# A hybrid decoder layer on one core: regrouped input blocks, a norm in one product, stores on two queues, and pooled products in split operands

## The chip, the core and the metric

The kernel runs on one core of a Trainium2 chip. The metric is the device time of one execution in microseconds (us). TensorE multiplies, VectorE and ScalarE copy, round and scale, GpSimd does side work, and SyncE (SP) and ScalarE issue the transfers from and to HBM. In the rows the engines are PE, DVE, ACT, POOL and SP.

## The reference

One layer works on 256 prompt tokens and 8 x 8 sample tokens, 320 columns in all, of width 2048:

```python
h = rms_norm(x, norm1)
u, q, f, i, g = split(h @ w_in)                      # 1024 columns each, 5120 in all
pool_out = (mean over windows 2/4/8/16 of u - u) @ w_pool[g] * pool_scale
o, S = hgrn2_recurrence(silu(q), 1 - forget, i, log(forget), S0)    # 8 heads of 128
o = rms_norm(o) * hg_norm * silu(g)
x = x + concat(pool_out, o) @ w_o
h2 = rms_norm(x, norm2)
x = x + (silu(h2 @ w_gate) * (h2 @ w_up)) @ w_down   # inner width 5632
y = rms_norm(x, norm_f)
```

Further outputs are the last 15 pooling rows of each sequence (for a sample: the last 7 of its cache and its 8 new ones) and the recurrent states. Everything is float32.

## The kernel before

Tokens are the 320 columns of every product, and features lie on the partitions. A float32 product is made of three passes: each operand is split into a rounded high part (ScalarE, `w_hi`, `a_hi`) and the rest (VectorE, `w_lo`, `a_lo`), and TensorE adds high x high, high x low and low x high (lines 416 to 418). A *unit* is 128 output columns: sixteen tiles of 128 input features (eleven for `w_down`) by three passes, in two halves. SP loads one weight block a unit into one of two raw buffers, and each of the two engines splits it half by half, so that TensorE finds the next unit ready. The order on each engine is written out by hand, with semaphores between them.

The first two units are special (lines 459 to 498). x is loaded in four column blocks ("quarters") of four tiles, in three row groups each (two of the prompt, one of the samples), and the first weights in four blocks beside them, from the queues of SP and ScalarE. TensorE warms up with `keep_busy`, then for each tile transposes x in three products into a PSUM bank, three tiles ahead; ScalarE makes `a_hi` of it, VectorE `a_lo`, both engines in turn keep a copy for the residual (`x_res`), and six products follow. The raw blocks are split in between by `first_piece`. ScalarE also squares x for the first norm, whose scale reaches the columns through a diagonal (`diagonals`), three broadcast products (`to_all`, called by `rms_first` after tile 3 of the fourth unit) and a copy on VectorE (`rms_row`).

Units 2 to 7 give the rest of the pooled channels u. For each of four groups GpSimd sums windows, VectorE makes `pooled` (`pool_means`), and `pool_product` (line 533) multiplies it by `w_pool`, unsplit, between two units. `tail_copy`, `pool_states` and `state_copy` turn the last 15 rows of all sequences and store them.

Then come eight heads of four units each in a loop (line 683). `rec_scores` stands at the end of a head's last unit: transposes of k and v, then many small score products, and right behind it the loop's turn. The output projection, the second norm (`rms_second` sums columns, `rms_second_all` broadcasts) and four FFN blocks in loops follow. In the last down projection each finished column tile is scaled (`y_part`), turned back by three transposes (`y_tiles`, line 763) between two units and copied to `yt` (`y_copy`). At the end stand column sums of the squares (lines 779 to 784), a square root, one Newton step in four operations (lines 1256 to 1259), the scaling of `yt` in six pieces by VectorE and ScalarE, and their stores.

## Time and profile before

| | us |
|---|---|
| median of three runs | 1422.78 (1422.42 to 1422.89) |
| the profiled execution | 1423.26 |
| its span, first to last instruction | 1421.5 |
| TensorE busy | 1400.6 |
| VectorE busy | 777.9 |
| ScalarE busy | 569.5 |
| GpSimd busy | 220.7 |

The span is what the rows cover; the rest of the execution's time lies around it. A busy TensorE is not TensorE at its peak, since products are pipelined: their records overlap, and the pace is the distance between the starts of two. The granted clock (PEclk) is a share of full speed, 0.994 in the mean. "issue" as the end of a wait means that the profile shows nothing that the engine waited for.

### The profile page before, as it was taken

What the parts mean: (1) busy time and instruction counts of PE and PEld (TensorE: products, weight loads), DVE (VectorE), ACT (ScalarE), POOL (GpSimd) and SP (SyncE); (2) the same over time, 40 slices, a digit from 0 to 9 for tenths busy, and PEclk for the clock granted to TensorE, in tenths of its full rate; (3) what the DMA queues carried; (4) which work ended last, traced back from release to release, by engine and by line L of the source; (5) the groups of instructions that cost most, each with busy time, mean ns of one, the idle gap of its engine ahead of it and who ended that gap; (6) DMA issues with size and microseconds to landing.
All of it is one profiled execution on the core that took longest, in us unless ns stands there. A gap on an engine that the chain in (4) does not pass through costs nothing.

```text
span 1421.5 us, 28076 instructions
## 1 busy us (share of the span) xinstructions
PE 1400.6 (99%) x10256; PEld 1386.4 (98%) x10256; DVE 777.9 (55%) x1202; ACT 569.5 (40%) x924; POOL 220.7 (16%) x329
## 2 busy tenths in 40 slices
PE   8999999999999999999999999999999999999996
PEld 6999999999999999999999999999999999999996
DVE  5668888887755544444444444444444444444443
ACT  5545555555533333333333333333333333333343
POOL 0255555555322100000000000000000000000131
PEclk9999999999999999999999999999999999999998
DMA  8545565555555555545655555565554565554453
GB/s 237 167 135 156 161 168 160 149 149 153 161 148 148 148 148 148 148 130 145 172 146 148 148 138 143 148 166 158 143 157 119 151 175 153 149 148 138 123 142 115
DMA packets 408217, 214.50 MB, mean 151 GB/s; under 512 B 4205, under 2 KB 405821, under 8 KB 408124
## 3 DMA queue, kind: packets, MB, share of 16 engines
q1 hardware_dynamic: 388775, 202.01, 52.1%
q10 hardware_dynamic: 19413, 12.10, 2.9%
q8 instruction: 18, 0.29, 0.1%
q14 instruction: 11, 0.09, 0.0%
HBM read 206.20 MB, written 7.89 MB: 151 GB/s over the span
## 4 chain that ended last, share of the span: by engine, by line
PE 98%; DMA 1%; issue 0%; DVE 0%; ACTq 0%; DVEq 0%; ACT 0%
PE bank L416 31%; PE bank L418 30%; PE bank L417 30%; DMA xt<-in_x_sample 1%; PE bank L533 1%; PE bank L657 0%; PE bank L492 0%; PE bank L763 0%; PE bank L493 0%; PE bank L494 0%; PE bank L699 0%; PE bank L632 0%; PE bank L701 0%; PE bank L700 0%; PE bank L590 0%
## 5 line engine op out<-in xcount | busy, mean ns | idle before, releaser
L416 PE MATMUL bank<-a_hi,w_hi 128*128 128x320 f32 x2016 | 626.4, 311 | 2.8 <-issue 2.8
L418 PE MATMUL bank<-a_hi,w_lo 128*128 128x320 f32 x2016 | 623.0, 309 | 0.0
L417 PE MATMUL bank<-a_lo,w_hi 128*128 128x320 f32 x2016 | 622.8, 309 | 0.0
L1170 DVE TENSOR_TENSOR w_lo<-w_raw,w_hi 128x1024 fp32r<-128x1024 f32 (+1 forms) x412 | 459.0, 1154 | 133.9 <-ACT w_hi L807 132.6
L807 ACT ACTIVATE w_hi<-w_raw 128x1024 fp32r<-128x1024 f32 (+1 forms) x412 | 383.5, 968 | 159.4 <-PE bank L418 138.3
L416 PEld LDWEIGHTS bank<-a_hi,w_hi 128*128 128x128 f32 x2016 | 378.5, 188 | 4.2 <-issue 3.4
L417 PEld LDWEIGHTS bank<-a_lo,w_hi 128*128 128x128 f32 x2016 | 378.5, 188 | 0.7
L418 PEld LDWEIGHTS bank<-a_hi,w_lo 128*128 128x128 f32 x2016 | 378.4, 188 | 0.0
L416 PE MATMUL bank<-h_hi,w_hi 128*128 128x320 f32 x704 | 218.5, 310 | 0.0
L418 PE MATMUL bank<-h_hi,w_lo 128*128 128x320 f32 x704 | 217.4, 309 | 0.0
L417 PE MATMUL bank<-h_lo,w_hi 128*128 128x320 f32 x704 | 217.3, 309 | 0.0
L1741 POOL TENSOR_TENSOR sq<-x 128x320 f32<-128x320 f32 x15 | 10.8, 721 | 903.0 <-DVE x L1590 903.0
L417 PEld LDWEIGHTS bank<-h_lo,w_hi 128*128 128x128 f32 x704 | 132.3, 188 | 0.0
L416 PEld LDWEIGHTS bank<-h_hi,w_hi 128*128 128x128 f32 x704 | 132.3, 188 | 0.0
L418 PEld LDWEIGHTS bank<-h_hi,w_lo 128*128 128x128 f32 x704 | 132.3, 188 | 0.0
L1068 ACT ACTIVATE h_hi<-hid 128x320 f32 (+1 forms) x44 | 20.8, 472 | 238.2 <-DVE hid L1558 238.2
L1064 ACT ACTIVATE sg<-zg 128x320 f32<-128x320 f32 x44 | 20.8, 473 | 176.1 <-DVE zg L1179 176.1
L1592 DVE TENSOR_TENSOR x_res<-x_res,bank 128x320 f32 (+1 forms) x48 | 23.4, 488 | 121.0 <-PE bank L418 121.0
L1179 DVE TENSOR_TENSOR zu<-bank,rms_bc 128x320 f32<-128x320 f32 x44 | 21.6, 492 | 120.1 <-PE bank L418 120.1
L1179 DVE TENSOR_TENSOR zg<-bank,rms_bc 128x320 f32<-128x320 f32 x44 | 21.6, 492 | 85.0 <-PE bank L418 85.0
L1698 POOL TENSOR_TENSOR kp<-kp,t 128x64 f32<-128x64 f32 x96 | 42.7, 464 | 4.2
L1190 DVE TENSOR_TENSOR h_lo<-hid,h_hi 128x320 f32 (+1 forms) x44 | 21.7, 492 | 32.1 <-ACT h_hi L1068 32.1
(262 smaller groups left out, 1214.4 us busy)
## 6 DMA issues: line engine op xcount, KB each, us to landing
w_raw<-in_w_gate SPq DMA_DIRECT2D x44, 1024.0 KB, 5.6
w_raw<-in_w_up SPq DMA_DIRECT2D x44, 1024.0 KB, 5.6
w_raw<-in_w_down SPq DMA_DIRECT2D x64, 704.0 KB, 4.8
w_raw<-in_w_in SPq DMA_DIRECT2D x38, 1024.0 KB, 5.8
w_raw<-in_w_o SPq DMA_DIRECT2D x16, 1024.0 KB, 6.1
s<-in_state_hgrn ACTq DMA_DIRECT2D x8, 512.0 KB, 4.3
out<-sn ACTq DMA_DIRECT2D x8, 512.0 KB, 5.3
xt<-in_x_prompt SPq DMA_DIRECT2D x6, 256.0 KB, 9.0
```

The lines of the kernel that those rows point to most:

```text
L416: pe.matmul(out, whi[:, par_, cols], r_hi, start=(k == 0), stop=False)
L417: pe.matmul(out, whi[:, par_, cols], r_lo, start=False, stop=False)
L418: last = pe.matmul(out, wlo[:, par_, cols], r_hi, start=False, stop=(k == last_k))
L533: last = pe.matmul(bk[:, 0:N], wp[:, g, kc, ct * P:(ct + 1) * P], pooled[:, kc, :], start=(kc == 0), stop=(kc == 1))
L807: act.activation(whi[:, par_, k0 * P:k1 * P], raw[:, par_, k0 * P:k1 * P], ACT.Copy)\
L1064: act.activation(sg[:, :], zg[:, :], ACT.Silu).then_inc(gate_act, 1)
L1068: act.activation(h_hi[:, j, :], hid[:, :], ACT.Copy).then_inc(hid_hi, 1)
L1170: dve.tensor_tensor(wlo[:, par_, cols], raw[:, par_, cols], whi[:, par_, cols].bitcast(F32), SUB)\
L1179: return dve.tensor_tensor(out, zb[par_][:, 0:N], rbc[:, :], MUL)
L1190: return dve.tensor_tensor(out_lo, src, out_hi.bitcast(F32), SUB)
L1592: dve.tensor_tensor(x1[:, j, :], x1[:, j, :], zb[par_][:, 0:N], ADD).then_inc(unit_read, 1)
L1698: last = pool.tensor_tensor(firsts, firsts, tl[l][:, c * m:(c + 1) * m, 2:3].to_broadcast([P, m, 2 ** l]), MUL)
```

## The change

- Front: the four blocks become five, of 2, 2, 4, 4 and 4 tiles. ScalarE's queue loads x of the prompt's second half and of the samples for the first two blocks; all else is SP's, from block 2 on with w ahead of x. TensorE transposes two tiles ahead of the first products and each next tile behind a tile's products, not ahead of them. `keep_busy` runs once instead of four times before it. The residual copies are VectorE's for tile 0 and the odd tiles, behind `a_lo`, the last two later; ScalarE's for the other even tiles. The square of the prompt's second half moves behind the tiles, and the first norm's broadcast from tile 3 to tile 6 of the fourth unit.
- Pooled products of groups 0 to 2 are made in three passes of split operands; `pooled_round` (ScalarE) and `pooled_rest` (VectorE) split both.
- Only the 8 new rows of each sample are turned and stored; the 7 old ones are copied from HBM to HBM by SP between two weight loads.
- The transposes of v in `rec_scores` move behind the score products.
- The second norm: one product of a matrix of ones with the summed squares gives the sum in all partitions at once, and root, reciprocal and Newton step run on all 320 columns.
- A Newton step takes three operations.
- The samples' outputs of two column tiles are turned together, so that they lie in all 128 partitions; they are stored in two halves, one on each queue. The early sums of the final norm move between the halves of the last unit, and the last down loop is partly written out.

```diff
+        CHUNKS = ((0, 2), (2, 4), (4, 8), (8, 12), (12, 16))
+        BEHIND = (1, 3, 7, 11)
+        X_ACT = tuple(range(2, KD, 2))
+        X_DVE = (0,) + tuple(range(1, KD, 2))
-        Y_DVE = ((0, slice(0, 512)), (0, slice(512, 1024)), (2, slice(0, D)), (1, slice(0, 1024)))
+        Y_DVE = ((0, slice(0, 512)), (0, slice(512, 1024)), (2, slice(0, HD)), (1, slice(0, 1024)))
...
@@ sync
-            for quarter in range(4):
-                load_x(sp, quarter, 0)
-                if quarter >= 2:
-                    load_x(sp, quarter, 1)
-                if quarter != 1:
-                    first_weights(sp, quarter)
+            for chunk in range(5):
+                if chunk >= 2:
+                    first_weights(sp, chunk)
+                load_x(sp, chunk, 0)
+                if chunk >= 2:
+                    load_x(sp, chunk, 1)
+                    load_x(sp, chunk, 2)
+                else:
+                    first_weights(sp, chunk)
...
+            sp.dma_start(pool_sample[0, :, 0:CACHE - TS, :], cache_pool[0, :, TS:CACHE, :]).then_inc(out_done, 16)
...
@@ tensor
-            keep_busy(4)
+            keep_busy(1)
-            for k in range(AHEAD):
+            for k in range(2):
                 x_transposes(k)
             for k in range(KD):
-                if k + AHEAD < KD:
-                    x_transposes(k + AHEAD)
...
+                for ahead in ((2, 3) if k == 0 else (k + AHEAD,)):
+                    if ahead < KD:
+                        x_transposes(ahead)
...
@@ pool_states
-                    pe.transpose(TK[0:NB * CACHE, c * P:(c + 1) * P], tails[:, c, 0:NB * CACHE], ident)
-                    last = pe.transpose(TK[0:CACHE, TP + c * P:TP + (c + 1) * P], tails[:, c, NB * CACHE:], ident)
+                    last = pe.transpose(TK[0:NS + CACHE, c * P:(c + 1) * P], tails[:, c, :], ident)
@@ pool_product
+                if g < NG - 1:
+                    pe.wait_ge(pooled_split, g + 1)
...
+                        hi, lo = (w[:, kc, ct * P:(ct + 1) * P] for w in (wp_hi, wp_lo))
+                        pe.matmul(bk[:, 0:N], hi, pooled_hi[:, kc, :], start=(kc == 0), stop=False)
+                        pe.matmul(bk[:, 0:N], hi, pooled_lo[:, kc, :], start=False, stop=False)
+                        last = pe.matmul(bk[:, 0:N], lo, pooled_hi[:, kc, :], start=False, stop=(kc == 1))
...
@@ spread_rms
-                if k == 3:
+                if k == 6:
@@ rec_scores: these five lines move from behind the transposes of k to the end
+                pe.wait_ge(unit_read, n)
+                pe.wait_ge(v_thrice, r + 1)
+                pe.transpose(TV[:, 0:P], vv[:, 0:P], ident)
+                pe.transpose(TV[:, P:TP], vv[:, P:TP], ident)
+                sample_thrice(TV, v_rep).then_inc(v_tr, 1)
@@ rms_second
-                token_stats(TV, (acc,), 0, stat_mm)
+                pe.matmul(TV[:, 0:N], ones[:, :], acc[:, :], start=True, stop=True).then_inc(stat_mm, 1)
@@ last down projection
-                        for i, (t0, t1) in enumerate(((0, P), (P, TP), (TP, N))):
-                            last = pe.transpose(bk[0:t1 - t0, i * P:(i + 1) * P], x2g[:, par_, t0:t1], ident)
+                        for i in range(2):
+                            last = pe.transpose(bk[:, i * P:(i + 1) * P], x2g[:, par_, i * P:(i + 1) * P], ident)
+                        if half:
+                            last = pe.transpose(bk[:, TP:TP + P], sample_pair(j, 1), ident)
...
-                    for bk in (TV, OT):
-                        pe.matmul(bk[:, 2:3], acc[:, N - P:N], meanc[:, 0:1], start=True, stop=True)
-                    column_means(TV, acc, y_early)
+                    def early_means():
+                        pe.wait_ge(x2_acc, KD - 1)
+                        column_means(TV, acc, y_early)
+                    unit(nd + KD - 2, 0, h_rhs, HALF_D, between=(None, y_tiles(KD - 3, 1, 1)))
+                    unit(nd + KD - 1, 1, h_rhs, HALF_D, between=(early_means, y_tiles(KD - 2, 0, 1)))
...
@@ scalar
+            def pooled_round(g):
+                act.wait_ge(wp_loaded, 16)
+                after(act, pool_mm, 2 * g)
+                act.activation(wp_hi[:, :, :], wp[:, g, :, :], ACT.Copy)
+                act.wait_ge(pooled_ready, g + 1)
+                act.activation(pooled_hi[:, :, :], pooled[:, :, :], ACT.Copy).then_inc(pooled_rounded, 1)
...
+                    act.activation(sg[:, :], TV[:, 0:N], ACT.Sqrt, bias=epst[:, 0:1], scale=1.0 / D).then_inc(rms_std, 1)
+                    act.activation(hid[:, :], TV[:, 0:N], ACT.Identity, bias=epst[:, 0:1], scale=1.0 / D)\
+                       .then_inc(ffn_mean, 1)
...
                 act.dma_start(y_prompt[0, t * P:(t + 1) * P, cols], yt[:, t, cols]).then_inc(out_done, 16)
+                if i == 0:
+                    act.wait_ge(y_scaled_v, 3)
+                    store_samples(act, 1)
@@ vector
-                step(dve.tensor_tensor(tmp, y, y, MUL))
+                step(dve.scalar_tensor_tensor(out=tmp, in0=y, scalar=-0.5, in1=y, op0=MUL, op1=MUL))
                 step(dve.tensor_tensor(tmp, tmp, mean, MUL))
-                step(dve.tensor_scalar(tmp, tmp, -0.5, 1.5, MUL, ADD))
-                step(dve.tensor_tensor(y, y, tmp, MUL))
+                step(dve.scalar_tensor_tensor(out=y, in0=tmp, scalar=1.5, in1=y, op0=ADD, op1=MUL))
...
+            def pooled_rest(g):
+                dve.wait_ge(pooled_rounded, g + 1)
+                split_rest(wp_lo[:, :, :], wp[:, g, :, :], wp_hi[:, :, :])
+                split_rest(pooled_lo[:, :, :], pooled[:, :, :], pooled_hi[:, :, :]).then_inc(pooled_split, 1)
...
             lower_bound()
+            pooled_rest(0)
             split_lo(U0 + 5, 1)
...
-                    diagonals(3, rms_diag)
-                    rms_row(2)
+                    dve.wait_ge(ffn_mean, 1)
+                    newton(rbc[:, :], hid[:, :], zu[:, :])
```

## Rows read from the trace of the kernel before

**Rows 1.** The page, part 1: busy time, share of the span, instructions.

```profile
PE 1400.6 (99%) x10256; PEld 1386.4 (98%) x10256; DVE 777.9 (55%) x1202; ACT 569.5 (40%) x924; POOL 220.7 (16%) x329
```

**Rows 2.** Waits of TensorE: what ended them: us in total, times, longest.

```profile
PE bank L461 <- DMA xt<-in_x_sample: 3.6, 2, 2.0
PE bank L416 <- issue: 2.8, 7, 0.5
...
PE bank L416 <- DVE x_res L1531: 0.4, 1, 0.4
```

**Rows 3.** Timeline, front: start, us, engine, line, op, out<-in, count [idle before].

```profile
9.49 1.06 ACT L834 ACTIVATE w_hi<-w_raw 128x1024 fp32r<-128x1024 f32 x1 [1.92 <-DMA w_raw<-in_w_in]
...
11.80 0.55 DVE L1238 SCALAR_TENSOR_TENSOR a_lo<-x_res,par,a_hi 128x320 fp32r<-128x320 f32 x1
...
12.45 0.39 PE L492 MATMUL bank<-a_hi,w_hi 128*128 128x320 f32 x1 [1.17 <-DVE a_lo L1238]
...
35.24 0.23 PE L500 MATMUL bank<-cst,v_rep 80*128 80x80 f32 x1
```

**Rows 4.** Chain that ended last, 14 to 37 us: start us, us, what.

```profile
16.47 0.27 PE bank L492
...
18.07 0.43 PE bank L461 x2
...
22.22 0.15 PE bank L492
...
23.10 0.22 PE bank L461 x2
```

**Rows 5.** Two front stretches: length, busy by engine (count), PEclk, DMA, GB/s.

```profile
14.00:16.00 2.00, 0.40 (x2) 0.43 (x3) 0.43 (x1) 1.51 (x3) 0.00 (x0) 0.53 1.08 239
20.00:22.00 2.00, 2.00 (x15) 1.96 (x13) 1.53 (x3) 1.08 (x3) 0.00 (x0) 0.76 1.15 302
```

**Rows 6.** The same view of two stretches of the tail.

```profile
1413.00:1414.00 1.00, 0.00 (x0) 0.00 (x0) 0.74 (x2) 0.74 (x1) 0.00 (x0) 0.50 1.06 402
1415.00:1418.00 3.00, 0.00 (x0) 0.00 (x0) 0.00 (x0) 0.00 (x0) 0.00 (x0) 0.50 1.05 228
```

**Rows 7.** DMA, 0 to 20 us in 40 slices; issues: KB, landing.

```profile
GB/s 0 0 0 53 139 188 160 41 152 320 322 379 393 279 268 197 244 283 377 387 373 367 363 358 352 344 305 240 236 246 254 221 281 315 375 365 334 320 302 223
...
w_raw<-in_w_in SPq DMA_DIRECT2D x1, 512.0 KB, 7.8
...
w_raw<-in_w_in SPq DMA_DIRECT2D x1, 512.0 KB, 13.7
```

**Rows 8.** Chain that ended last, four later stretches.

```profile
59.13 2.16 PE bank L533 x8
...
475.31 0.54 PE bank L441 x6
...
480.45 0.22 PE bank L447 x2
...
480.89 0.36 PE bank L450 x2
...
1397.07 0.33 PE bank L763 x3
1397.39 0.15 PE bank L416
...
1407.73 0.34 PE bank L784 x4
```

**Rows 9.** Timeline, VectorE, pooled group 0 and tail.

```profile
54.44 1.68 DVE L1222 TENSOR_SCALAR lb_tmp<-lb_tmp 128x8 f32<-128x8 f32 x1
56.03 2.35 DVE L1170 TENSOR_TENSOR w_lo<-w_raw,w_hi 128x1024 fp32r<-128x1024 f32 x2
...
1411.81 1.94 DVE L1630 TENSOR_SCALAR yt<-yt,stat 64x2048 f32<-64x2048 f32 x2
```

**Rows 10.** Timeline, TensorE, first row after a head's turn.

```profile
153.79 0.38 PE L416 MATMUL bank<-a_hi,w_hi 128*128 128x320 f32 x1 [0.46 <-issue]
```

More of the change, by code:

```diff
@@ L206, in hybrid_kernel @@
                              "cache_loaded", "s0_loaded"))
[L207 to L208 removed]
+        x_loaded = [[sem(f"x_loaded{chunk}{i}") for i in range(3)] for chunk in range(5)]
+        w_first = [sem(f"w_first{chunk}") for chunk in range(5)]
         first_hi, first_lo, w2_loaded, w3_loaded, x_pad = (
@@ L435, in h_rhs @@
                 return h_hi[:, k, :], h_lo[:, k, :]
-            def token_stats(out_bank, parts, which, signal):
-                for i, (t0, t1) in enumerate(((0, P), (P, TP), (TP, N))):
-                    for src in parts:
-                        last = pe.matmul(out_bank[0:t1 - t0, i:i + 1], src[:, t0:t1], meanc[:, which:which + 1],
-                                         start=src is parts[0], stop=src is parts[-1])
-                last.then_inc(signal, 1)
             def to_all(out_bank, signal):
@@ L486, in _ @@
                 cols = slice(k * P, (k + 1) * P)
-                if k % 4 == 0:
-                    pe.wait_ge(first_hi, k // 4 + 1)
-                    pe.wait_ge(first_lo, k // 4 + 1)
+                for chunk in range(5):
+                    if k == CHUNKS[chunk][0]:
+                        pe.wait_ge(first_hi, chunk + 1)
+                        pe.wait_ge(first_lo, chunk + 1)
                 for u in range(2):
@@ L754, in h_tile, with y_tiles @@
                     pe.wait_ge(hid_lo, KB * b + k + 1)
-                def y_tiles(j, par_):
+                def y_tiles(j, par_, half):
                     def go():
@@ L767, in ffn @@
                 unit(nd, 0, h_rhs, HALF_D, tile_wait=h_tile)
-                unit(nd + 1, 1, h_rhs, HALF_D, between=(None, y_tiles(0, 0) if final else None))
+                unit(nd + 1, 1, h_rhs, HALF_D, between=(None, y_tiles(0, 0, 0) if final else None))
                 if final:
                     for k in range(2):
-                        unit(nd + 2 + k, k, h_rhs, HALF_D, between=(None, y_tiles(1 + k, 1 - k)))
-                with pe.Fori(2 if final else 1, KD // 2) as j:
+                        unit(nd + 2 + k, k, h_rhs, HALF_D, between=(None, y_tiles(1 + k, 1 - k, 0)))
@@ L773, in ffn, with down_pair @@
+                def down_pair(j, half_of):
                     for k in range(2):
                         unit(nd + 2 * j + k, k, h_rhs, HALF_D,
-                             between=(None, y_tiles(2 * j + k - 1, 1 - k) if final else None))
+                             between=(None, y_tiles(2 * j + k - 1, 1 - k, half_of[k]) if final else None))
+                if final:
+                    with pe.Fori(2, KD // 4) as j:
+                        down_pair(j, (0, 0))
+                    down_pair(KD // 4, (0, 1))
+                    for j in range(KD // 4 + 1, KD // 2 - 1):
+                        down_pair(j, (1, 1))
+                else:
+                    with pe.Fori(1, KD // 2) as j:
+                        down_pair(j, (0, 0))
@@ L776, in ffn @@
                 if final:
                     def column_means(out_bank, src, signal):
-                        for i, (t0, t1) in enumerate(((0, P), (P, TP), (TP, N))):
-                            last = pe.matmul(out_bank[0:t1 - t0, i:i + 1], src[:, t0:t1], meanc[:, 0:1],
-                                             start=True, stop=True)
+                        for i in range(2):
+                            pe.matmul(out_bank[:, i:i + 1], src[:, i * P:(i + 1) * P], meanc[:, 0:1], start=True, stop=True)
@@ L781, in column_means @@
+                        for rows in (slice(0, NS), slice(NS, P)):
+                            last = pe.matmul(out_bank[rows, 2:3], src[:, TP:N], meanc[:, 0:1], start=True, stop=True)
                         last.then_inc(signal, 1)
-                    pe.wait_ge(x2_acc, KD - 1)
-                    for bk in (TV, OT):
-                        pe.matmul(bk[:, 2:3], acc[:, N - P:N], meanc[:, 0:1], start=True, stop=True)
-                    column_means(TV, acc, y_early)
+                    def early_means():
+                        pe.wait_ge(x2_acc, KD - 1)
+                        column_means(TV, acc, y_early)
@@ L810, in _ @@
             load_params(act, PARAMS[:1], norm1_loaded)
-            for quarter in range(4):
-                if quarter < 2:
-                    load_x(act, quarter, 1)
-                if quarter == 1:
-                    first_weights(act, 1)
-                load_x(act, quarter, 2)
+            for chunk in range(2):
+                load_x(act, chunk, 1)
+                load_x(act, chunk, 2)
             act.wait_ge(fill_done, 3)
@@ L824, in square @@
                 rows, at = (P if i < 2 else NS), 2 * i + half
-                for quarter in range(2 * half, 2 * half + 2):
-                    act.wait_ge(x_loaded[quarter][i], 16)
+                for chunk in ((0, 1, 2), (3, 4))[half]:
+                    act.wait_ge(x_loaded[chunk][i], 16)
                 after(act, ss_ready, squares[0])
@@ L912, in _ @@
             pool_hi(0)
+            pooled_round(1)
             pool_hi(1)
```

235 lines of the change are left out of this document (121 added, 114 removed).

## The prediction

> **What bounds the kernel now.** I read the page first: TensorE is busy for 99% of the span [rows 1]. Nearly all of the span is its own work, so a change gains only where it takes work from TensorE, where TensorE idles, or where it runs at half clock. The table of waits names the idle places: 3.6 us on the input DMA, 2.8 us in seven stops called "issue", and only 0.4 us once for VectorE in the middle [rows 2]. Work added to VectorE or ScalarE is therefore free while it stays on time.
>
> Next the front. The first product starts at 12.45 us, after pieces of x and w have landed and been rounded (1.06 us) and split [rows 3]. TensorE then stands 2.0 us for the sample part of x [rows 2], and leaves the first two units at 35.24 [rows 3]. In the chain of this stretch a product takes 0.27 us at 16.47 but 0.15 at 22.22, a pair of transposes 0.43 us at 18.07 and 0.22 at 23.10 [rows 4]; six products run from 22.22 to 23.10, 0.88 us or 0.147 each. The granted clock is 0.53 of full between 14 and 16 us and 0.76 between 20 and 22 [rows 5]: 2.4 GHz fell to 1.2 at about 14.1, in the wait for x, and came back at about 21.0, after some 5 us of work without a stop; 6.8 us at half.
>
> Last the tail: behind the last product come 14 us of statistics, scaling and stores, in which the rate drops to 228 GB/s from 1415 to 1418 us, against 402 from 1413 to 1414 [rows 6].
>
> **The change part by part.** I sum against the profiled execution, 1423.26 us (span 1421.5 and 1.8 around it), 0.48 above the median of three, 1422.78.
>
> *Front.* Four column blocks become five; the first two hold two tiles each instead of four, and from the third on w goes ahead of x, all on SP's queue. ScalarE issues five loads instead of eight, SP sixteen instead of nine; the parameter rows stand behind SP's, but are wanted only after the first products. By queue order block 0 is complete with 0.66 MB moved, block 1 with 1.25, block 2 with 2.43, block 3 with 3.61, block 4 with all 4.79. Adding up the half-microsecond slices of the rate [rows 7], the old kernel had moved these amounts by 5.5, 7.2, 11.0, 14.7 and 18.6 us. Its last piece, issued at 6.30, landed 13.7 us later [rows 7], at 20.0, 1.4 us behind its bytes; with that lag the new blocks land at 6.9, 8.6, 12.4, 16.1 and 20.0. (The old first w piece, issued at 1.67, took 7.8 us [rows 7], to 9.5; block 0 beats it by 2.6.) From block 0 to the first product: half a rounding (0.53), a_hi and a_lo (0.55 each) [rows 3] and 0.25 of handovers, 1.9 in all: 8.8 us instead of 12.45.
>
> Then the products of tile 0 (0.88), the transposes of tiles 2 and 3 (0.33 each), the products of tile 1 (0.88): 11.2. The transposes of tile 4 now stand in front of the products of tile 2 and wait for block 2: 12.4 plus 0.33. From there 14 tiles of 0.88 and 11 sets of transposes of 0.33, 15.9 us, if no block is late: blocks 3 and 4 are wanted at about 17 and 22, after they land. End 28.7 against 35.24: 6.5 gained at full clock. But TensorE idles more between 5 and 12.4 us than before (three warming products are gone, and the two small blocks hold 1.8 us of products), so I expect a fall of the clock here too. No fall costs nothing; one as long as before, 6.8 us, costs 6.8 x (1 - 0.15/0.27) = 3.0 [rows 4, 5]. I take 1.6, as part of it would lie in idle time. Front: **-4.9** (-2 to -6.5).
>
> *TensorE work removed*, all of it on the path:
> - Pooled products, groups 0 to 2: four products take 2.16 us [rows 8]; twelve at 0.147 take 1.76. 3 x 0.40 = -1.2. For each group ScalarE gains two roundings and VectorE two subtractions, of 512 and 640 columns: about 1.3 us by the 1.17 of a 1024-column one [rows 9].
> - Second norm: column sums 0.54, broadcasts 0.44 for two and 0.36 [rows 8], some 0.2 of refilling behind each of the two; one product of 0.54 replaces them: -1.2. The new chain (two ScalarE operations, a reciprocal, three steps, all 320 wide) has a reciprocal without a row; between 0.2 and 2 us for it, it is done before 481.3, when the old broadcast ended.
> - Pooled states: two transposes fewer in each of four groups, at 0.11 (0.33 for three [rows 8]): -0.9. Output transposes: one fewer in each of the first eight of sixteen column tiles: -0.9.
>
> *The v transposes moved behind the scores.* At the end of each head TensorE runs small products and then the loop's turn: the next unit starts at 153.79, after 0.46 of "issue" [rows 10]. In the last down loop three transposes stand ahead of such a turn, and the unit follows them at once [rows 8]. Here four (0.44 us) will stand there. If they cover it, the 2.8 us go [rows 2]; if TensorE's queue can't reach ahead over them, nothing. I take two thirds: **-1.9** (0 to -2.8). ScalarE's copies of v come about 0.9 later; they are wanted half a unit on, 3.5 us away.
>
> *Tail.* The early sums move between the halves of the last unit and grow from six records to eight: 0.54 x 8/6 = +0.7 on the path; the four records of L784 that go (0.34 [rows 8]) lay beside VectorE's square. The final sums grow by two records, +0.2; one Newton step goes, -0.2. VectorE's sample scaling, 2048 columns wide, is most of the 1.94 us of the last two [rows 9]; at 1024 columns the store behind it starts about 0.5 sooner. The 512 KB sample store from 64 rows lies where the rate dips; had those 3 us run at 400 GB/s, 1.3 would go [rows 6]. For the two halves and the 0.5 together I take -1.2; ScalarE's second scaling now waits for VectorE's third, +0.4, beside the other stores. Tail **-0.5** (+0.8 to -1.5). The Trainium skill speaks against the second queue: DMA: Bandwidth & Descriptors, section "Issuing engines are not separate DMA queues", has all issuing engines' transfers run on the same 16 DMA engines, so that a second issuer saves only the time of issuing. By that the tail would be +0.2 and the sum 0.7 less; the trace shows the dip, not its cause.
>
> *Covers that could go.* The first norm's broadcast moves from tile 3 to tile 6 of its unit (+1.3 us), since one square moves behind the tiles. VectorE's new subtractions of group 0 then start about 57.4 on the old clock (56.03 plus that), as its lower-bound steps, one of 1.68 us, hold it till then [rows 9]; 1.3 later they are done, 58.7, and the product is due at 59.13 [rows 8]. Cover 0.4 us; without it each microsecond costs one. Taken: 0. The DRAM-to-DRAM copy of old pooled rows joins SP's queue between weight loads, for which TensorE never waited after the front [rows 2]: 0; uncovered, its 224 KB would cost 0.7 at the rates of rows 7.
>
> Sum: 4.9 + 1.2 + 1.2 + 0.9 + 0.9 + 1.9 + 0.5 = 11.5, so 1411.8 for an execution like the profiled one and 1411.3 for the median.
>
> **The rivals.**
> 1. *The front is worth little:* the blocks, now in rows of 1 KB, land later, or the clock falls for as long as before, and the turns stay uncovered. Front -2.5, turns 0: 1415.6 us. For it: the lag of 1.4 is read from one piece. Against: the old front had to wait for pieces of twice the size.
> 2. *Group 0's subtractions are late.* If VectorE is held once or twice more as in the 1.68 us step, product 0 waits some 2.2 us: 1413.5.
> 3. *Slower: the clock stays at half through the front.* Two small blocks between DMA waits, then transposes ahead of every tile. At half clock 96 products cost 0.12 more each and 48 transposes 0.105 [rows 4], +16.6 us; the front ends at 45.3, +10.1, less the 6.6 gained elsewhere: 1426.3. It decides once about 29 us of the front run at half clock (13.1 gained, 0.45 lost per microsecond). Against it: from 16 us on the old front ran without a stop and had its clock back at 21 [rows 5], and the new one has continuous work from 12.7. The skill's TensorE: Matmul & The Clock Gate, section "HAM oscillation — how this bites in real kernels", describes this rival: work shorter than the DMA waits between it starts at the low clock every time.
> 4. *Everything is covered:* no fall, all turns hidden, stores at full rate: front -6.5, turns -2.8, tail -1.5: 1407.8.
>
> **How the numbers follow.** Forecast 0.66, rival 1 0.14, rival 2 0.07, rival 3 0.04, rival 4 0.09. The range 1407 to 1416.5 takes in rivals 1, 2 and 4 with the bounds beside them, and leaves out rival 3 and the joint far ends. A measurement of this kernel can tell about 0.2%, 2.8 us, from no change. Faster by more than that: all but rival 3 and the worst of rival 1, 0.92; same 0.04; slower 0.04.
>
> **What would show it.** First product near 8.8 us, first two units over near 30; a half-clock stretch of less than 6.8 us; a table of waits without most of the issue stops; twelve records of 0.147 per pooled product, with no wait ahead; one product in place of the second norm's broadcasts; a store rate without the dip. It would be most wrong if TensorE waits for VectorE in the first 60 us, or if the granted clock is at half past 20 us.

## The result: 9.5 us faster, and the profile after

The changed kernel took 1413.38 us (median of 4 runs, 1412.29 to 1414.82) against 1422.84 for the kernel before (1422.42 to 1423.27): 0.9934 of its time, 95% interval 0.9917 to 0.9951, 9.46 us less. Its profiled execution took 1412.63 us with a span of 1410.7, 10.8 less than the span of before. Run again beside the first experiments it took 1412.58 against 1423.31.

The page of the kernel after: span and busy times. TensorE is busy for 7.6 us less than in [rows 1]. Below it stand two windows of the front in the columns of [rows 5] (length, busy by engine, PEclk, DMA share, GB/s): the granted clock is 1.00 in both, and in every other window of two microseconds up to 30, so in this execution it never fell there.

```profile
span 1410.7 us, 27998 instructions
...
PE 1393.0 (99%) x10236; PEld 1380.4 (98%) x10236; DVE 781.0 (55%) x1196; ACT 573.8 (41%) x932; POOL 219.8 (16%) x329
```
```profile
10.00:12.00 2.00, 0.96 (x7) 0.69 (x5) 1.32 (x4) 2.00 (x4) 0.00 (x0) 1.00 1.06 251
12.00:14.00 2.00, 0.99 (x8) 1.02 (x9) 1.28 (x2) 0.43 (x2) 0.00 (x0) 1.00 1.08 351
```

The waits of TensorE after (what ended them: us in total, times, longest). Of the two lines that [rows 2] began with, the input DMA is down from 3.6 to 2.0, and the line "issue" is gone. VectorE's `a_lo` (L1285) now stands twice: once ahead of the first product, as before ([rows 3], 1.17), and once where nothing was waited for before. Its `sq` (L1675), in the tail, is new.

```profile
PE bank L474 <- DMA xt<-in_x_sample: 2.0, 1, 2.0
PE bank L504 <- DVE a_lo L1285: 1.9, 2, 1.0
PE bank L480 <- DVE eps_col L1242: 1.1, 1, 1.1
PE bank L805 <- DVE sq L1675: 0.8, 1, 0.8
PE bank L433 <- DVE x_res L1591: 0.3, 1, 0.3
```

The front after, TensorE's timeline (start, us, engine, line, operation, count, idle time before): first product, wait for block 2, a stop that no step of the prediction had, and the end of the first two units. They answer to [rows 3].

```profile
8.31 0.38 PE L504 MATMUL bank<-a_hi,w_hi 128*128 128x320 f32 x1 [0.99 <-DVE a_lo L1285]
...
13.01 0.41 PE L474 MATMUL bank<-cst,xt 128*128 128x128 f32 x2 [2.05 <-DMA xt<-in_x_sample]
...
28.61 0.39 PE L504 MATMUL bank<-a_hi,w_hi 128*128 128x320 f32 x1 [0.93 <-DVE a_lo L1285]
...
30.45 0.23 PE L515 MATMUL bank<-cst,v_rep 80*128 80x80 f32 x1
```

Where the 10.8 us went follows from the starts of TensorE's rows at the same points of both timelines. The stages add up to the difference of the spans.

| stretch of TensorE's program | before | after | change |
|---|---|---|---|
| to the end of the first two units | 35.26 | 30.48 | -4.78 |
| from there to the first head's scores (pooled channels) | 82.70 | 80.86 | -1.84 |
| from these scores to the output loop (eight heads) | 255.03 | 252.53 | -2.50 |
| output loop | 102.16 | 102.16 | 0 |
| from the second norm to the last down loop | 859.74 | 858.54 | -1.20 |
| last down loop with its transposes | 72.35 | 72.26 | -0.09 |
| last product to end of span | 14.26 | 13.87 | -0.39 |

The stores after (windows: length, busy by engine, PEclk, DMA share, GB/s), to be held against [rows 6]. The dip to 228 GB/s over three microseconds is now one to 305, as long as before but less deep, and from the first store's issue to the last landing it is 9.2 us, after 9.5.

```profile
1402.00:1403.00 1.00, 0.00 (x0) 0.00 (x0) 0.47 (x1) 0.54 (x1) 0.00 (x0) 0.50 1.03 383
1403.00:1404.00 1.00, 0.00 (x0) 0.00 (x0) 0.00 (x0) 0.61 (x1) 0.00 (x0) 0.50 1.06 410
1404.00:1407.00 3.00, 0.00 (x0) 0.00 (x0) 0.00 (x0) 0.00 (x0) 0.00 (x0) 0.50 1.01 305
1407.00:1408.00 1.00, 0.00 (x0) 0.00 (x0) 0.00 (x0) 0.00 (x0) 0.00 (x0) 0.50 1.00 401
```

### The profile page after: what moved, and what is told of

It is laid out like the page before. It is cut to its first block, busy times and chain, and to the rows that moved or that the text cites. A ratio compares the mean times of both kernels' runs of the same rounds, so it can differ in the third digit from the quotient of the medians.

```text
span 1410.7 us, 27998 instructions
## 1 busy us (share of the span) xinstructions
PE 1393.0 (99%) x10236; PEld 1380.4 (98%) x10236; DVE 781.0 (55%) x1196; ACT 573.8 (41%) x932; POOL 219.8 (16%) x329
## 4 chain that ended last, share of the span: by engine, by line
PE 94%; POOL 2%; issue 1%; SPq 1%; DMA 1%; DVE 0%; ACT 0%; DVEq 0%; POOLq 0%; ACTq 0%
PE bank L433 30%; PE bank L434 30%; PE bank L435 30%; DMA w_raw<-in_w_in 1%; SPq L343 0%; PE bank L679 0%; PE bank L721 0%; PE bank L722 0%; PE bank L723 0%; POOL km L1748 0%; POOL wa L1712 0%; PE bank L654 0%; POOL kp L1756 0%; PE bank L607 0%; PE bank L663 0%
## 5 line engine op out<-in xcount | busy, mean ns | idle before, releaser
L1799 POOL TENSOR_TENSOR sq<-x 128x320 f32<-128x320 f32 x15 | 10.8, 720 | 901.0 <-DVE x L1649 901.0
```

The costliest lines, as they stand in the source:

```text
L1799: pool.tensor_tensor(sq[:, :], x2[:, k, :], x2[:, k, :], MUL).then_inc(x2_sq, 1)
```

## The experiments

Lines are those of the changed kernel. "Front" is the time at which the first two units are over (row L515 or its like), "tail" the time from the last product to the end of the span. Each of the first eight runs had its kernel before beside it at 1422.8 to 1423.3 us, the last four at 1422.4 to 1422.6.

Outside the span lie 1.7 to 1.9 us in the 34 executions of the kernel before that stand beside the runs, and 1.7 to 2.0 in most of the others, but 2.3 to 2.9 in sixteen: all four of `again` and of `means_behind`, three of four of `hi_behind` and of `equal_blocks`, one of `v_back` and one of `one_queue`. No profile shows what lies there. The medians of these runs can be 0.8 to 1.1 us too long beside the others, so spans are given where it matters.

### The front: blocks, clock and a stop

**The changed kernel again.** No edit.

> The changed kernel, unedited, as the base of the runs beside it, and for a second look at its front. Its four times lie 2.5 us apart (1412.29 to 1414.82), those of the kernel before 0.85. Theory: the front decides the spread; in the profiled execution the clock never fell (first two units over at 30.45 us); in another it falls in the wait for block 2 and the front ends 1 to 2 us later, up to 32.4. Rival: the spread lies in the stores of the tail, then the front ends at 30.4 to 30.6 again and the time from the last product to the end of the span, 13.7 us in the first profile, moves by 1 us or more.

Measured: 1412.58 us (1412.50 to 1414.92); front 29.77, no fall of the clock, tail 13.8. So the front moves by 0.7 us between two executions whose clock stayed up: the wait for block 2 was 1.79 instead of 2.05, the stop further on 0.71 instead of 0.93. The tail moves by 0.1, and the whole difference of the two spans, 0.7, is the front's. Two later profiles with the same front (`v_back`, `means_behind`) do show a fall behind the wait for block 2 (in `means_behind` the granted clock is 0.52 between 13 and 16 us), but with fronts of only 30.7 and 31.0: the tiles are later there, and the stop further on is gone. So the front does move, as the theory has it, but such a fall doesn't make it 1 to 2 us later, and the two profiles can't show the 2.5 us; the run with plain pooled products, below, shows a front that could.

**The rounding for unit 2 behind the last tile** (ScalarE).

```
                 if k == 8:
                     square(0, 0)
-                if k == 13:
-                    act.wait_ge(w2_loaded, 16)
-                    hi_piece(2, 0, 0, HALF[0])
+            act.wait_ge(w2_loaded, 16)
+            hi_piece(2, 0, 0, HALF[0])
             square(0, 1)
```

> Only ScalarE's rounding of the first half of unit 2's weights moves from behind tile 13 to behind the last tile. Theory: the 0.93 us that TensorE stands ahead of tile 13 is ScalarE waiting there for weights that land at 25.99; without it the first two units end at 29.5 instead of 30.45 and the time falls by 0.9, to 1412.5. Rival: ScalarE or VectorE are late for the last tiles by their own work, then a stop of 0.3 to 0.9 us shows up at tile 13, 14 or 15 again; or unit 2 then waits for its own weights, rounded later, and gives the gain back at 29.5: 1413.4.

Measured: 1412.65 us (1411.58 to 1413.28). The stop is gone (it stood ahead of tile 14, behind tile 13's products), and the front ends at 28.60, 1.2 to 1.8 us earlier; 0.2 to 0.7 of this is an earlier block 2, and from the end of the wait for it the two units take 16.27 us instead of 17.44 and 17.21. But unit 2 then waits 0.20 for its weights, and at the first head TensorE waits for GpSimd. The two rows in the timeline, and between them GpSimd's two copies of v, which VectorE's `v` released:

```profile
29.04 0.38 PE L433 MATMUL bank<-a_hi,w_hi 128*128 128x320 f32 x1 [0.20 <-DVE w_lo L1214]
...
118.49 3.10 POOL L1728 TENSOR_TENSOR vm<-v,cst 96x512 fp32r<-96x512 f32 x2 [12.13 <-DVE v L1234]
...
121.65 0.50 PE L679 MATMUL bank<-vm,k 128*128 128x512 f32 x1 [0.49 <-POOL vm L1728]
```

That place costs 0.09 in both profiles of the changed kernel, and 0.3 to 0.5 in five of the others. So theory and rival were both partly right: the stop was ScalarE's, but the gain at the end of the span was 0.2 us against one profile of the changed kernel (1410.0) and 0.9 against the other. What the edit may give is evenness: the spans of its four runs lie within 1.0 us, those of the changed kernel's eight within 3.1. Four runs make that likely and don't show it.

**Four equal blocks.**

```
-        CHUNKS = ((0, 2), (2, 4), (4, 8), (8, 12), (12, 16))
+        CHUNKS = ((0, 4), (4, 8), (8, 12), (12, 16))
-        BEHIND = (1, 3, 7, 11)
+        BEHIND = (3, 7, 11)
```

> Four blocks of four tiles, as before the change, with all else as changed (w ahead of x from the third block on, one queue, the tiles' order). Theory: as TensorE stands 2.05 us for block 2 in the changed kernel, the early start of the two small blocks is given back there. With four tiles to a block the first product comes at 11.0 us (1.25 MB moved at 7.2, 1.4 lag, 1.05 rounding, 1.35 for the rest), but work goes on without that wait, and the two units end at 30.4 to 30.9: 1413.4 to 1413.9. Rival 1, as the forecast had it: each microsecond of the later start is lost, first product 2.7 later, end at 33: 1416. Rival 2: the longer idle time ahead of 11 us makes the clock fall, and the end comes 1 to 3 us later than in the theory.

Measured: 1415.78 us (1415.47 to 1416.41); first product 11.76, front 32.22. The windows give the reason (columns as above): TensorE did nothing from 6.2 to 9.2 us, and the granted clock is at half (1.2 GHz) through the first transposes and products.

```profile
6.00:9.00 3.00, 0.23 (x1) 0.00 (x0) 0.00 (x0) 0.19 (x1) 0.00 (x0) 0.95 1.06 251
9.00:12.00 3.00, 1.75 (x7) 1.41 (x8) 2.03 (x4) 1.92 (x3) 0.00 (x0) 0.50 1.10 264
12.00:15.00 3.00, 3.00 (x13) 2.96 (x14) 0.91 (x3) 0.62 (x2) 0.00 (x0) 0.50 1.10 347
15.00:17.00 2.00, 2.00 (x14) 2.00 (x14) 1.66 (x4) 2.00 (x5) 0.00 (x0) 0.87 1.08 202
```

There is no later wait, as in the theory, but the clock fell, as in its second rival. By its numbers alone rival 1 (33 us, 1416) fits as well; the next run decides between them.

**The same with warming products.** Four equal blocks, and four more idle products.

```
-            keep_busy(1)
+            keep_busy(4)
             pe.wait_ge(fill_done, 3)
             pe.wait_ge(x_pad, 1)
             for k in range(2):
                 x_transposes(k)
+            keep_busy(1)
```

> Four equal blocks again, with four more of TensorE's warming products laid into its idle time: three ahead of the first transposes, one ahead of the first product. Nothing else. With four equal blocks the clock fell at 8.7 us, after some 2.5 us of idle time, and came back at 15.5; first product 11.76, two units over at 32.25. Theory: the small blocks are worth the clock, not the start. With the idle time filled the clock stays up, the first product comes at 11.3 (its transposes run at full clock), and the units end at 30.0 to 30.6, as early as with the small blocks (29.8 to 30.5): 1413.0 to 1413.8, against 1415.8 without the warming. Rival: the later start is what costs; then the end stays near 32 and the time near 1415.5, clock or no clock.

Measured: 1413.13 us (1412.84 to 1413.26), 2.65 less than without them. In the profiled executions the span is 1.8 shorter, of which 1.3 are the front's, 30.93 instead of 32.22, and the heads give 0.5; the rest of the 2.65 lies outside the span. The clock is at full in each stretch; below the windows stands the row at which the front is over:

```profile
6.00:9.00 3.00, 2.68 (x7) 0.89 (x5) 0.00 (x0) 0.15 (x1) 0.00 (x0) 1.00 1.07 283
9.00:12.00 3.00, 1.90 (x9) 1.13 (x10) 1.97 (x3) 1.85 (x3) 0.00 (x0) 1.00 1.10 293
```
```profile
30.93 0.23 PE L516 MATMUL bank<-cst,v_rep 80*128 80x80 f32 x1
```

The theory holds for the time; the first product is no earlier (11.8), and the front 0.3 later than it said. At full clock the two small blocks are worth 0.5 to 1.2 us (30.93 against 30.45 and 29.77), though the first product comes 3.5 later without them. The rest they give back in the wait for block 2 and in the stop behind tile 13, which the four equal blocks, whose tiles come later, don't have; against the front without that stop (`hi_behind`, 28.60) they would be worth 2.3. The Trainium skill, TensorE: Matmul & The Clock Gate, section "HAM oscillation — how this bites in real kernels", says that work which is short beside the DMA waits around it starts at the low clock each time; these two runs agree: 0.50 of the clock at the first products with the wait empty, 1.00 with it filled. Each time is too much here: behind the small blocks, between waits of 1.5 to 2.3 us, the clock fell in two of eight profiles.

**The kernel before, with warming products.** Its loads and blocks stay as they were.

```
-            keep_busy(4)
+            keep_busy(5)
...
             for k in range(AHEAD):
                 x_transposes(k)
+            keep_busy(1)

             for k in range(KD):
+                if k == 1:
+                    keep_busy(2)
```

> The kernel before, with four more warming products in the idle time of its front: one behind the parameter transpose, one ahead of the first product, two ahead of the transposes that wait 2.0 us for block 1 of x. Nothing else. Theory: 3.0 of the 4.8 to 5.4 us that the front gave are the clock alone, which fell here at 14.1 and stayed at half for 6.8 us; with the clock kept up the first two units end at 32.2 instead of 35.24, and the time is 1419.8 to 1420.3; the new order of the loads is worth the other 1.8 to 2.4. Rival: the old front would then wait for its later blocks instead (the last one lands at 20.0), or the warming products delay the tiles, and it ends at 33.5 to 35; then the order of the loads was the larger part.

Measured: 1421.03 us (1420.79 to 1421.63, 10 runs) against 1422.58, ratio 0.9989 (0.9979 to 0.9998); clock at full throughout, and the front ends at 32.93 instead of the 35.24 of [rows 3]:

```profile
32.93 0.23 PE L503 MATMUL bank<-cst,v_rep 80*128 80x80 f32 x1
```

So of the front's 4.8 us in the profiles 2.3 are the clock alone, and the other 2.5 come from the order of the loads, the blocks and the tiles. Theory, with the clock's share 0.7 too large. In the medians the warming gives only 1.6, as the fall differs from one execution of the kernel before to the next: of the thirteen beside this run two have spans of 1421.7 and 1421.8 at a mean granted clock of 0.994, but one of 1419.1 at 0.997, where the warmed kernel's ten lie (1419.0 to 1419.9 at 0.996 to 0.997).

### The turns

**The transposes of v back ahead of the scores.**

```
                 sample_thrice(TK, k_rep).then_inc(k_tr, 1)
+                pe.wait_ge(unit_read, n)
+                pe.wait_ge(v_thrice, r + 1)
+                pe.transpose(TV[:, 0:P], vv[:, 0:P], ident)
+                pe.transpose(TV[:, P:TP], vv[:, P:TP], ident)
+                sample_thrice(TV, v_rep).then_inc(v_tr, 1)
...
                 last.then_inc(sc_mm, 1)
-                pe.wait_ge(unit_read, n)
...
```

> Only the transposes of v go back to where they stood, ahead of the scores. Theory: they hide the loop's turn; without them each head's stretch between two units is 0.32 us longer again in seven heads and 0.4 in the last (2.50 against 2.16 us in the profiles), 2.7 us in all, and the table of waits shows issue stops of 2.8 us again: 1416.1. Rival: the stops went because something else in the new code let the queue run ahead; then nothing comes back, 1413.4.

Measured: 1414.62 us (1413.12 to 1415.14), 2.0 more than the changed kernel beside it, or 2.5 by the median spans. The waits of TensorE, same columns as above: the stops are back.

```profile
PE bank L433 <- issue: 2.6, 6, 0.5
...
PE bank L721 <- issue: 0.3, 1, 0.3
```

The eight heads take 254.86 us instead of 252.53, 2.3 more where the theory said 2.7. The theory stands.

**Two of the four.** The first two transposes of v go ahead of the scores, the other two stay ahead of the turn.

> Of the four transposes of v two stand ahead of the scores again, and two stay ahead of the loop's turn. Theory: what stands there hides the turn for as long as it takes: two transposes are 0.22 us, so of each stop of 0.43 to 0.47 us some 0.22 is left, 1.5 to 1.8 us in all. Rival: anything that stands there lets the queue run on, two cover it like four, and no stop is left; or all of it comes back, 2.8.

Measured in the trace: six stops of 0.11 to 0.14 us, none at the first head or the last. The first of them in TensorE's timeline (start, us): the two transposes end at 147.62, the next unit begins at 147.76.

```profile
145.45 0.27 PE L593 MATMUL bank<-cst,kp 128*128 128x128 f32 x1
...
147.20 0.42 PE L585 MATMUL bank<-cst,v_rep 128*96 128x128 f32 x2
147.76 0.39 PE L433 MATMUL bank<-a_hi,w_hi 128*128 128x320 f32 x1
```

The stops of 0.42 to 0.47 are down by some 0.3, which is more than the two transposes last, 0.22; but a stop begins where a record ends, and these ends are modelled. The starts say it better: from the first transpose of k to the next unit's first product the six heads take 2.46 to 2.51 us in `v_back`, 2.28 to 2.31 here and 2.14 to 2.17 in the changed kernel, whose same turn is this:

```profile
144.59 0.27 PE L593 MATMUL bank<-cst,kp 128*128 128x128 f32 x1
...
146.76 0.39 PE L433 MATMUL bank<-a_hi,w_hi 128*128 128x320 f32 x1
```

So two transposes gain 0.17 to 0.23 a turn, about as long as they last, and four 0.31 to 0.36. That is the theory's mechanism; against the changed kernel the eight heads take 1.0 us more, not 1.5 to 1.8, as there was less to hide than the stops show. The rival falls. Its one run took 1414.71 us, which says nothing on the turns, as its front ended at 31.3 with a stop of 1.56 behind tile 13.

### Pooled products

**Plain operands again for groups 0 to 2.**

```
-                if g < NG - 1:
-                    pe.wait_ge(pooled_split, g + 1)
...
-                        if g == NG - 1:
+                        last = pe.matmul(bk[:, 0:N], wp[:, g, kc, ct * P:(ct + 1) * P], pooled[:, kc, :],
+                                         start=(kc == 0), stop=(kc == 1))
...
-            pooled_round(0)
...
-            pooled_rest(0)
...
```

> The pooled products of groups 0 to 2 go back to plain operands (four products each); their roundings on ScalarE and subtractions on VectorE go. Theory: TensorE's part is 0.35 to 0.42 us a group longer again, 1.2 in all, and that is all of it: 1413.8 to 1414.6. Rival: the 4.5 us that the split adds to VectorE (0.68 and 0.81 us a group) is what makes VectorE late at the first head, where TensorE stood 0.5 us for GpSimd's copies of v in the run with the rounding moved; then VectorE reaches that place earlier, the stop there (0.09 here) goes, and part of the 1.2 comes back: 1413.2 to 1413.7.

Measured: 1412.30 us, with runs of 1411.70, 1412.15, 1412.45 and 1416.24, of which the profiled one is the last. From the end of the first two units to the product of group 3 TensorE takes 69.08 us instead of 68.15: the split is worth 0.93, and the time of the kernel can't show that beside a front that moves by more: the median is even 0.3 below that of the changed kernel run again, and misses the theory's range. The rival falls: VectorE has less to do, yet at the first head TensorE waited 0.47.

The profiled run shows one source of the spread. ScalarE waits 2.4 us for the weights of unit 2 behind tile 13, TensorE stands 2.24, the clock falls, and the front ends at 32.8. ScalarE's and TensorE's rows in the timeline, then the window behind them (columns as above):

```profile
26.86 1.06 ACT L829 ACTIVATE w_hi<-w_raw 128x1024 fp32r<-128x1024 f32 x1 [2.37 <-DMA w_raw<-in_w_in]
...
29.46 0.61 PE L504 MATMUL bank<-a_hi,w_hi 128*128 128x320 f32 x1 [2.24 <-DVE a_lo L1275]
```
```profile
30.00:32.00 2.00, 2.00 (x9) 2.00 (x8) 1.71 (x3) 0.12 (x2) 0.00 (x0) 0.50 0.97 300
```

In the seven profiles of these blocks with this rounding behind tile 13 the weights landed between 24.8 and 26.8 us, and the stop there was between 0 and 2.24.

### The tail

**Both halves of the sample rows from one queue.**

```
                 else:
                     store_samples(sp, 0)
+                    store_samples(sp, 1)
...
-                if i == 0:
-                    act.wait_ge(y_scaled_v, 3)
-                    store_samples(act, 1)
```

> Both halves of the sample rows are stored by SP, one after the other; ScalarE no longer waits for VectorE's third scaling between its own two. Theory (the stores are bound by the 16 DMA engines, not by who issues them): from the last product to the end of the span 13.8 us as before, within 0.3; the second half is issued 0.06 to 0.6 us later, but ScalarE's last store 1.0 us earlier. Rival: two queues keep the rate up; on one queue the rate falls to some 230 GB/s again for 2 to 3 us, and the tail is 1 us longer: 14.8.

Measured: 1412.39 us (1411.76 to 1412.58); tail 14.1 against 13.8 and 13.9. The windows of the stores:

```profile
1403.00:1404.00 1.00, 0.00 (x0) 0.00 (x0) 0.00 (x0) 0.00 (x0) 0.00 (x0) 0.50 1.04 356
1404.00:1405.00 1.00, 0.00 (x0) 0.00 (x0) 0.00 (x0) 0.00 (x0) 0.00 (x0) 0.50 1.06 188
1405.00:1408.00 3.00, 0.00 (x0) 0.00 (x0) 0.00 (x0) 0.00 (x0) 0.00 (x0) 0.50 0.99 333
```

The theory: there is a dip on one queue or two. The second queue is worth no more than 0.4 us, and hardly that is shown: in other runs with this tail on two queues it is 13.8 to 14.1 (13.99 in `v_back`, 14.09 in `v_two`).

**The early sums behind the last unit.**

```
-                    unit(nd + KD - 1, 1, h_rhs, HALF_D, between=(early_means, y_tiles(KD - 2, 0, 1)))
+                    unit(nd + KD - 1, 1, h_rhs, HALF_D, between=(None, y_tiles(KD - 2, 0, 1)))
+                    early_means()
                     pe.wait_ge(last_sq, 1)
```

> The eight records of the early sums go from between the halves of the last unit to behind it, where TensorE waits 0.78 us for VectorE's square. Theory: they lay on the path with 0.64 us; behind the last product they lie in that wait, and the time falls by 0.6 (last product to end of the span stays 13.8, the last unit is 0.64 shorter). Rival: the transposes of tile 14 and the eight records (0.3 and 0.64) end only 0.2 us ahead of the square, and VectorE takes up the early sums later than now, behind the square; then the final sums move by up to 0.3 and 0.3 to 0.6 is left.

Measured: 1412.45 us (1410.99 to 1413.58). The last unit takes 4.92 us instead of 5.67, the tail 14.0 instead of 13.8 to 13.9, and the wait for VectorE's square is 0.22 instead of 0.78: 0.5 to 0.6 gained, as in the theory. The median hides it: this front's clock fell in the profiled run (front 31.04), and 2.5 to 2.9 us of each execution lie outside the span.

### A faster version

**Six blocks, with both moves** (`hi_behind` and `means_behind`).

```
-        CHUNKS = ((0, 2), (2, 4), (4, 8), (8, 12), (12, 16))
+        CHUNKS = ((0, 2), (2, 4), (4, 6), (6, 8), (8, 12), (12, 16))
-        BEHIND = (1, 3, 7, 11)
+        BEHIND = (1, 3, 5, 7, 11)
```

> Three edits of the changed kernel together: ScalarE's rounding for unit 2 behind the last tile, the early sums behind the last unit, and six blocks instead of five (2, 2, 2, 2, 4 and 4 tiles). Theory: block 2, at two tiles, is complete with 1.84 MB instead of 2.43 and lands at some 10.5 us, so the wait of 1.8 to 2.0 us falls to 0 to 0.3, the clock stays up in every execution, and the first two units end at 27.5 to 28.5; but VectorE and GpSimd are not earlier at the first head, where 0.5 us or more is then waited: of the front's 2 us 0.5 to 1 is left. With 0.6 from the sums: 1411.0 to 1411.8, all executions within 1 us. Rival: smaller pieces lower the load rate, and blocks 4 and 5 come late, with a wait of 0.5 to 1 us ahead of tile 8 or 12: 1412.0 to 1412.6.

Measured: 1409.80 us (1408.88 to 1410.20) against 1422.58, ratio 0.991 (0.9894 to 0.9927), with the next run the shortest time here; every run of it is below every run of the changed kernel. TensorE's waits on x are gone, and the front ends at 26.93:

```profile
PE bank L480 <- DVE eps_col L1242: 1.1, 1, 1.1
PE bank L504 <- DVE a_lo L1285: 1.0, 1, 1.0
PE bank L433 <- DVE x_res L1591: 0.3, 1, 0.3
PE bank L805 <- DVE sq L1675: 0.2, 1, 0.2
PE bank L433 <- DVE w_lo L1215: 0.2, 1, 0.2
```

More was kept than expected: the first head cost 0.09 here, not 0.5. With that the theory on this place falls. It is not that VectorE and GpSimd come at a fixed time; what decides between 0.09 and 0.5 is open.

**Eight blocks of two tiles**, with both moves.

> The three edits of the run with six blocks, with eight blocks of two tiles each. In that run the last block was complete at 18.56 us; in eight runs with five blocks at 19.7 to 21.3, though the bytes and the queues are the same. Theory 1: smaller pieces (rows of 1 KB, two tiles of w) move faster, some 330 against 280 GB/s; then the last of eight blocks is complete at 18.6 or before. Theory 2: that one execution was lucky; then the last block comes at 19.7 to 21.3. TensorE gains nothing by it in either case: in the run with six blocks it worked without a stop from 11 us on, and the first two units ended at 27.37; the time stays at 1409 to 1410.5. Rival: 32 issues on SP at about 0.5 us each (the last at 14) come too late for the last blocks, TensorE waits 0.3 to 1 us ahead of tile 12 or 14, and the time is 1410.5 to 1411.5.

Measured: 1409.71 us (1409.33 to 1410.18), the same. The last block is complete at 19.67, between the theories, since its last piece is issued only at 15.49; the DMA engines run out of work (columns as above, share of the DMA engines next to last):

```profile
17.00:19.00 2.00, 2.00 (x17) 2.00 (x16) 1.11 (x3) 2.00 (x6) 0.00 (x0) 1.00 0.77 214
19.00:21.00 2.00, 2.00 (x17) 1.99 (x16) 2.00 (x6) 1.90 (x5) 0.00 (x0) 1.00 0.22 50
```

The weights of unit 2, behind these in the queue, came so late that unit 2 waited 0.86 for them. For the rate of small pieces only the first eight tiles can be compared: complete at 11.55 and 11.75 us in pieces of two tiles, at 12.1 to 13.0 in the eight profiles of five blocks, whose third holds four. That small pieces land sooner is likely; why is open.

## Why the prediction was right, and which steps were not

The time came out 2.1 us above the forecast and within its range. By the profiled execution, against which the sum was made, 10.8 us went instead of 11.5. Step by step:

- **Front, -4.9: measured -4.8, by luck, as two errors cancel.** Block 0 to 4 landed at 6.3, 8.4, 12.8, 17.0 and 21.2 us (said: 6.9, 8.6, 12.4, 16.1, 20.0), and the first product came at 8.31 (8.8). Tile 2 began 0.55 late. The step that failed is "14 tiles and 11 sets, if no block is late": it looked for late blocks of x and w, and not at what ScalarE does between the tiles. There it waits for the *next* unit's weights, and TensorE stood 0.93, with refilling 1.25. (A wait of TensorE for VectorE in the first 60 us is what the prediction named as a sign of being most wrong.) Full-clock end 30.45, not 28.7. The other error was the 1.6 us for a fall of the clock: there was none in the profiled execution. Of eight profiles with five blocks five show none, two show one behind the wait for block 2, one the fall behind tile 13.
- **The price of the clock.** The sum priced 6.8 us at half with 3.0 [rows 4, 5]. Taken away by warming products it gave 2.3 in the kernel before. Of the 6.8 us 1.5 lay in the wait for x, which ended at 15.60; the other 5.4, by the same rates, are 2.4. With four equal blocks it gave 1.3 of the front. Rival 3 at its full extent didn't occur; its mechanism did, in small.
- **Pooled products, -1.2: measured -0.93.** The mechanism was right and the size was off: twelve products by 0.147 hold only where TensorE runs on without a break. Against the kernel before, groups 1 and 2 gained the 0.40 each that was said, refilling included, and group 0 only some 0.1, where the first product took 0.38. The chain that ended last shows it (start, us, what):

```profile
53.69 0.22 PE bank L537 x2
53.91 0.03 issue
53.94 0.38 PE bank L553
54.32 0.14 PE bank L554
```

  VectorE's last subtraction for this product ended at 53.79, TensorE's work ahead of it at 53.91: of the cover that was put at 0.4 us 0.1 was left. Rival 2 was that near. With the transposes of the states (-0.9, as said) the stretch is 1.84 shorter; said was 2.1.
- **Second norm, -1.2: measured -1.20.** One product (two records, 0.54) replaces all, and nothing waits for its chain.
- **Output transposes, -0.9, and early sums, +0.7:** -0.87 and +0.75; the last down loop is 0.09 shorter in all.
- **Turns, -1.9: measured -2.50,** of which the turns themselves are 2.55 and the end of the last head 0.1; the first head's wait for GpSimd gives 0.17 back. The bounds were right (0 to -2.8), the choice of two thirds was too careful. Moving the transposes back brought the stops back, so the cause is shown, not only argued.
- **Tail, -0.5: measured +0.4** (early sums +0.75, the rest -0.39). The step that failed is the -1.2 for the stores: 2.21 instead of 2.73 us of VectorE's scaling did let the halves go earlier, but from the first scaling to the end of the span it is 10.44 us against 10.49. What did come, 0.34, lies ahead of the scaling: the Newton step gives 0.2, as said, and in the kernel before the early sums ended 0.2 behind VectorE's square, not beside it, so that the final sums now begin 0.15 earlier. The dip was taken for a property of the 64-row store; it comes with 128 rows and two queues too. The prediction named the rule that spoke against it (the Trainium skill, DMA: Bandwidth & Descriptors, section "Issuing engines are not separate DMA queues") and put the tail at +0.2 by it; with one queue the tail was at most 0.4 us longer, hardly beyond what it varies by, and the trace agrees with the rule.
- **DRAM-to-DRAM copy, 0:** TensorE waits for no weights of the heads after it.
- **Median.** The forecast took the profiled execution for a typical one. The changed kernel's eight executions spread over 2.6 us. Part of this may be the stop behind tile 13, which hangs on a landing (one profile shows it, for the other executions it is argued). The kernel before spreads no less, though its first four lay within 0.85: the 34 executions beside the experiments took 1420.73 to 1424.46, from a span of 1418.9 at a mean granted clock of 0.997 to one of 1422.7 at 0.994. Its profiled execution, 1421.5 at 0.994, is one with a long fall. Of the 10.8 us in the profiles 9.5 to 10.7 are left in the medians.

Over the whole sum, too, errors cancel: the turns gave 0.6 more than said, the tail 0.9 less. Most of the gain was not where the change looks largest. Of the front's 4.8 us in the profiles 2.3 are a clock that stays up (35.24 to 32.93) and 2.0 the new order of the loads and of the work on the tiles (32.93 to 30.93, both at full clock), which no run takes apart; the small blocks are worth 0.5 to 1.2, net of the stop that they bring with them.

## What to carry to other kernels

Ask of each engine that feeds the first tiles what *else* stands in its program between them: an early start of the next stage's work, put behind a load, stops the tiles when that load is late, and it spreads the times. Before splitting loads to start earlier, see whether idle time ahead of the first products costs the clock; here idle products alone gave 2.3 of the front's 4.8 us in the profiles, 1.6 in the medians. Ahead of a loop's turn put work that is ready by then, and work for the end of the kernel only where an engine waits anyway.

## What the runs showed of the hardware

- TensorE stood 0.42 to 0.47 us at a loop's turn behind small products. By the starts of the next units two transposes of 0.11 us each ahead of the turn gained 0.17 to 0.23 of it, four 0.31 to 0.36, and with four no stop is left.
- GpSimd's copy of v (96 x 512) takes 1.04 us for the first of a head's two and 2.1 for the second, in each profile. VectorE's subtraction of weights that begins beside the second took 2.06 instead of 1.22, at each head.
- Eight tiles of x and w, in pieces of two tiles, were complete 0.3 to 1.4 us sooner than with a third block of four, on the same queues (two profiles against eight).
- The 2.6 MB of stores at the end run at 380 to 410 GB/s at their height and dip to 190 to 320 for two or three microseconds, with one queue or two and with 64 or 128 rows.
